# Gate sums on VectorE, low-rank gate and meta scores in column groups, six loads moved to SyncE

## Chip, cores and metric

One Trainium2 chip, 8 cores. Each core computes one of the 8 sequences; the cores exchange nothing. The metric is the device time of the slowest core in microseconds. TensorE (PE) multiplies, VectorE (DVE) and ScalarE (ACT) read its results from the PSUM banks, GpSimd (POOL) raises variances to the power -1/2 and issues casting DMAs, SyncE (SP) issues the other DMAs.

## The reference

A layer on x of 8 x 4096 x 1024 (f32) with 16 learned meta tokens ahead of each sequence:

```python
h = layer_norm(concat(meta, x))
q_s, k_s, v_s, q_g, k_g, v_g, r_g, g_lr = split(h @ w_in + b_in)   # 512,128,128,256,256,512,512,16
o_s = sliding_window_gqa(q_s, k_s, v_s, sinks)     # 8 heads, 2 kv heads, window 128, meta tokens always visible
gate_logit = g_lr @ w_gate_lr2 + b_gate_lr2        # rank 16 -> 256 channels
log_g = log_sigmoid(gate_logit) / 16
o_g = chunked_gla(q_g, k_g, v_g, log_g)            # needs running sums of log_g over the tokens of a chunk
o_g = rms_norm(o_g) * silu(r_g)
h = layer_norm(ALPHA * h + concat(o_s, o_g) @ w_out)
h = layer_norm(ALPHA * h + swiglu(h))              # 1024 -> 2816 -> 1024
```

## The kernel before

A core works through 8 blocks of 512 tokens (4 tiles of 128). All instructions follow from one list of steps (kind, block, index); each engine walks the whole list and emits its own part of each step, so the list is the order of every queue, the DMA queues among them. Semaphores tie the parts together. `FIRST` is the hand-set list for block 0's projections and attention up to the front of block 1; `step_order` builds the rest: while block b goes through its gate and up matmuls (`gg`, `gp`: halves) and down matmuls (`dn`), block b+1 goes through its front (`front_steps`: k, vs, q, gl, lg, sp, cu, qg, kg, vg, rg), its tiles (`tile_steps`) and its norms. The last norms of block b-1 (n2, m2) are strewn over the front, one after each step. `bank_plan` gives the steps other than gg, gp and dn the four PSUM banks 0 to 3, the longest free first; block 0's scores use banks 4 to 7.

The steps that the change touches:
- **vs, gl, lg, sp, cu** (gates). vs multiplies each tile of tokens by 144 columns (128 of v, 16 of the low-rank gate; weights in WVG), tokens on partitions. ScalarE copies the 16 columns to GLT (L934), gl turns them round with four f32 matmuls against an identity (L666), ScalarE copies the result to GLR, lg multiplies it by WG2 with tokens on partitions (L677), ScalarE takes Exp and Ln (L953, L960), and cu forms the running sums over each tile of 128 tokens as four f32 matmuls per half against the triangle TRI (L689), with channels on partitions again. ScalarE turns the sums into factors (EBL, EB1, EB2; L975 to L977), by which VectorE scales qg and kg as it takes them from PSUM (L1163, L1171).
- **sc** (scores), per tile and kv head k: a matmul for the tile's own keys (L804), one for the tile before (L806), one for the 16 meta keys (L807, with 128 stationary columns of which 16 are used), then three Exps on ScalarE.
- **sp of block 0** also issues six loads on ScalarE's queue, four of w_out (L963) and two of norm vectors (L965); W_OUT's second half is made of them by ScalarE in rg of block 0 (L1008).
- **o, am, pv**: squares of the gated output go to SQJ, which lies in GE, L1020; OSB has two slots.

In block 0 the meta tokens have matmuls of their own in several steps (L696: their gate sums; L739: their state). Weights come as f32 in block 0: POOL casts them to bf16 on the way in, SyncE stores them to DRAM copies (wi_s, gu_s, wd_s), from which later blocks load them into five to nine slots.

Of the kernel before, what the change touches and what calls it, by code (L numbers as in the profile page):

```python
# [27 lines left out]
C_TRI, C_Q, C_K, C_QG, C_KG, C_GLR, C_GN, C_SINK, C_NH, C_EPS, C_ID = 0, 128, 136, 138, 140, 142, 143, 144, 152, 156, 160  # L28
NC32 = 288
# [60 lines left out]
def end_steps(b, nblk, dn):  # L90
# [70 lines left out]
CHUNK = {"k": lambda i: ("wi", 0), "vg": lambda i: ("wi", 1 + i), "qg": lambda i: ("wi", 3),  # L161
# [58 lines left out]
def bank_plan(order):  # L220
# [3 lines left out]
    for n, step in enumerate(order):  # L224
        kind, b, i = step
        k = NBANK.get(kind, 0)
        if b == 0 and kind in ("sc", "pv", "op"):
            banks[step] = {"sc": [4, 5, 6], "pv": [7], "op": [4 + 2 * (i % 2), 5 + 2 * (i % 2)]}[kind]
# [26 lines left out]
def build(nblk):  # L255
# [7 lines left out]
    w_vg = di("w_vg", [128, 1152])  # L263
# [31 lines left out]
    with ExitStack() as es:  # L295
# [3 lines left out]
        WVG = sb("WVG", [128, 8, 144], BF16)  # L299
# [32 lines left out]
        OSB = sb("OSB", [128, 2, TB], BF16)  # L332
        OT = [sb(f"OT{i}", [128, 8, 128], BF16) for i in range(2)]
        SS = sb("SS", [128, 2, 4], F32)
# [17 lines left out]
        VGM = HM[0:16, 1456:1712].bitcast(BF16)  # L352
        LNR = [TOK[8 + m][0:1, :] for m in range(2)]
        ONE = TOK[10][0:1, 0:128]
        GLT = OGB[:, 0:512].bitcast(F32)
        SQJ = GE[:, 0, :].bitcast(BF16)
        GLRM = HM[0:32, 1712:1728]
        IDF = C32[:, C_ID:C_ID + 128]
        IDB = C16[:, B_ID:B_ID + 128]
        TRI = C32[:, C_TRI:C_TRI + 128]  # L360
# [993 lines left out]
```

## Time and profile before

| | us |
|---|---|
| median of 3 runs | 1542.56 (1539.03 to 1543.17) |
| the profiled execution | 1540.13 |
| its span on the slowest core | 1538.6 |
| TensorE busy | 1471.3 (96%) |
| VectorE busy | 975.0 (63%) |
| ScalarE busy | 553.7 (36%) |
| GpSimd busy | 233.1 (15%) |

Busy is the time in which at least one instruction of the engine runs. Matmuls overlap, so a group's mean duration is longer than its distance from one to the next: 128x512 matmuls last 379 ns and start every 215 ns. An f32 matmul leaves two records. A few matmul records are missing from the trace (a row with x7 stands for eight).

### The profile page before, as it was taken

The page shows a single profiled execution, that of the slowest core. Times are in us where ns is not written, and L with a number is a line of the kernel's source. Part 1 is how long each engine was busy: PE and PEld are TensorE (multiplying, and loading weights), DVE is VectorE, ACT ScalarE, POOL GpSimd, SP SyncE. Part 2 cuts the span into 40 slices and gives each one's busy share as a digit, 9 for nine tenths or more (in the row PEclk, how much of TensorE's full clock was granted, in tenths as well). Part 3 has the DMA queues.
Part 4 walks back from the last instruction along what each step waited for, and adds up shares of the span by engine and source line. Part 5 has one row for each costly group of instructions (what it writes and reads, how often), then busy time and mean ns, then how long its engine had stood idle before and what let it go on. Part 6 is the DMA issues. An engine that isn't in the chain of part 4 may idle for free.

```text
span 1538.6 us, 27100 instructions; the slowest of 8 cores (1531.9 to 1538.6 us)
## 1 busy us (share of the span) xinstructions
PE 1471.3 (96%) x8996; PEld 799.8 (52%) x9162; DVE 975.0 (63%) x1736; ACT 553.7 (36%) x1066; POOL 233.1 (15%) x241
## 2 busy tenths in 40 slices
PE   4878999989999999999999999999999999999997
PEld 2545655546554564556545565455655456544443
DVE  6387466665676756667576666667567675762735
ACT  3276433333333523334333333335233343331110
POOL 4021111320111200112011111012011120110201
PEclk9979999999999999999999999999999999999999
DMA  9881799976433463335533355334633354234652
GB/s 179 232 215 60 151 219 216 196 192 218 155 104 123 168 206 107 110 127 182 192 100 109 129 192 179 110 110 164 198 127 108 117 187 138 102 110 143 197 167 110
DMA packets 65571, 236.47 MB, mean 154 GB/s; under 512 B 7294, under 2 KB 7678, under 8 KB 65304
## 3 DMA queue, kind: packets, MB, share of 16 engines
q1 hardware_dynamic: 54204, 193.79, 39.0%
q0 software_dynamic: 10368, 37.79, 12.2%
q10 hardware_dynamic: 864, 3.15, 0.7%
q8 instruction: 78, 1.28, 0.3%
q14 instruction: 57, 0.47, 0.1%
HBM read 219.26 MB, written 38.54 MB: 168 GB/s over the span
## 4 chain that ended last, share of the span: by engine, by line
PE 88%; DMA 4%; issue 3%; DVE 3%; ACT 1%; POOL 1%; ACTq 0%; SPq 0%; DVEq 0%; POOLq 0%
PE PB L608 61%; PE PB L849 16%; DMA wd_s<-WS 2%; PE PB L638 1%; PE PB L804 1%; PE PB L806 1%; PE PB L807 1%; PE PB L689 1%; DMA WS<-w_fd 1%; PE PB L677 1%; DVE LNS L1056 1%; PE PB L820 1%; PE PB L823 0%; DVE TOK L1073 0%; PE PB L779 0%
## 5 line engine op out<-in xcount | busy, mean ns | idle before, releaser
L608 PE MATMUL PB<-HT,WS 128*128 128x512 bf16 x3091 | 714.6, 379 | 10.9 <-DMA WS<-gu_s 2.5
L608 PEld LDWEIGHTS PB<-HT,WS 128*128 128x128 bf16 x3200 | 306.7, 98 | 344.3 <-issue 6.0
L849 PE MATMUL PB<-WS,AT 128*128 128x512 bf16 x1291 | 294.8, 379 | 2.8 <-DMA WS<-w_fd 0.2
L556 POOL TENSOR_TENSOR LNS<-LNS,C 128x1 f32<-128x1 f32 (+1 forms) x97 | 140.5, 1449 | 899.2 <-DVE LNS L1060 899.1
L1044 ACT ACTIVATE SGF<-PB 128x512 f32<-128x512 f32 x176 | 105.0, 597 | 365.0 <-PE PB L608 342.2
L1277 DVE SCALAR_TENSOR_TENSOR SGF<-SGF,PB 128x512 f32<-128x512 f32 x176 | 120.6, 685 | 164.9 <-ACT SGF L1044 163.9
L849 PEld LDWEIGHTS PB<-WS,AT 128*128 128x128 bf16 x1328 | 127.3, 98 | 148.4 <-issue 4.9
L1285 DVE SCALAR_TENSOR_TENSOR AT<-SGF,PB 128x512 bf16<-128x512 f32 x176 | 120.2, 683 | 41.7 <-PE PB L608 38.9
L1073 DVE SCALAR_TENSOR_TENSOR TOK<-TOK,LNS,LNC 128x1024 f32<-128x1024 f32 x95 | 121.7, 1282 | 31.0 <-POOL LNS L556 31.0
L908 ACT ACTIVATE HT<-PB 128x1024 bf16<-128x1024 bf16 x64 | 64.6, 1022 | 178.4 <-PE PB L638 178.4
L1063 DVE SCALAR_TENSOR_TENSOR TOK<-TOK,LNS,LNC 128x1024 f32<-128x1024 f32 x96 | 122.5, 1276 | 0.0
L608 PE MATMUL PB<-W_OUT,OT 128*128 128x512 bf16 x501 | 115.6, 381 | 2.1 <-ACT PT L1033 0.9
L608 PE MATMUL PB<-WS,HT 128*128 128x256 bf16 x896 | 102.8, 275 | 0.0
L1302 DVE SCALAR_TENSOR_TENSOR TOK<-TOK,PB 128x512 f32<-128x512 f32 x60 | 37.2, 682 | 95.8 <-PE PB L849 95.8
L608 PEld LDWEIGHTS PB<-WS,HT 128*128 128x128 bf16 x896 | 88.1, 99 | 15.1 <-issue 0.4
L1272 DVE SCALAR_TENSOR_TENSOR TOK<-TOK,PB 128x512 f32<-128x512 f32 x64 | 43.9, 687 | 73.7 <-PE PB L608 73.4
L608 PEld LDWEIGHTS PB<-W_OUT,OT 128*128 128x128 bf16 x512 | 50.1, 98 | 61.9 <-issue 4.3
L891 ACT ACTIVATE HB<-TOK 128x1024 bf16<-128x1024 f32 x64 | 66.5, 1050 | 35.8 <-DVE TOK L1073 35.8
L1033 ACT ACTIVATE PT<-PB 128x512 bf16<-128x512 f32 x64 | 38.0, 594 | 113.2 <-PE PB L804 109.7
L1055 DVE BATCH_NORM_STATS2 LNS<-TOK 128x6 f32<-128x512 f32 x92 | 63.4, 689 | 5.6 <-DVE TOK L1272 5.2
L1056 DVE BATCH_NORM_STATS2 LNS<-TOK 128x6 f32<-128x512 f32 x96 | 64.9, 676 | 0.4
L638 PE MATMUL PB<-C,HB 128*128 128x128 bf16 x512 | 40.1, 226 | 15.4 <-ACT HB L891 15.4
(157 smaller groups left out, 1470.1 us busy)
## 6 DMA issues: line engine op xcount, KB each, us to landing
WS<-gu_s SPq DMA_DIRECT2D x154, 512.0 KB, 3.5
WS<-wd_s SPq DMA_DIRECT2D x77, 512.0 KB, 3.3
WS<-wi_s SPq DMA_DIRECT2D x51, 512.0 KB, 4.6
TOK<-x SPq DMA_DIRECT2D x32, 512.0 KB, 8.6
out<-TOK POOLq DMA_DIRECT2D x28, 512.0 KB, 4.4
WS<-w_gu POOLq DMA_DIRECT2D x15, 512.0 KB, 12.9
gu_s<-WS SPq DMA_DIRECT2D x15, 512.0 KB, 12.8
WS<-w_fd POOLq DMA_DIRECT2D x11, 512.0 KB, 11.7
```

The source lines that it names most:

```text
L556: pool.tensor_tensor(out=L[:, 14:15], in0=L[:, 14:15], in1=C32[0:L.shape[0], C_NH:C_NH + 1], op=ALU.pow).then_inc(g_rs, 1)
L608: ins = pe.matmul(o, lhsT=l, rhs=r, start=(idx == 0), stop=(idx == n - 1))
L849: ins = pe.matmul(PB[own + j][:, :], lhsT=AT[:, fc, j * 128:(j + 1) * 128], rhs=W[:, w0:w0 + 512], start=(fc == 0), stop=(fc == NFC - 1))
L891: act.activation(out=HB[n % 2][:], in_=TOK[tok(b, i)][:], func=AF.Copy).then_inc(a_hb, 1)
L908: act.activation(out=dst[:, :, i * 128:(i + 1) * 128], in_=PH[bk[0]].rearrange("p (k t) -> p k t", k=8), func=AF.Copy).then_inc(a_ht, 1)
L1044: act.activation(out=SGF[i % 2][:], in_=PB[4 if i % 2 == 0 else 6][:, :], func=AF.Tanh, scale=0.5).then_inc(a_sg, 1)
L1055: dve.bn_stats(out=L[:, 0:6], in_=t[:, 0:512])
L1056: dve.bn_stats(out=L[:, 6:12], in_=t[:, 512:1024]).then_inc(d_ls, 1)
L1063: dve.scalar_tensor_tensor(out=t, in0=t, scalar=L[:, 12:13], in1=LNC[0:P, gain, :], op0=ALU.subtract, op1=ALU.mult).then_inc(d_lt, 1)
L1073: dve.scalar_tensor_tensor(out=t, in0=t, scalar=L[:, 14:15], in1=LNC[0:P, gain + 1, :], op0=ALU.mult, op1=ALU.add).then_inc(d_lo, 1)
L1277: dve.scalar_tensor_tensor(out=SGF[i % 2][:], in0=SGF[i % 2][:], scalar=1.0, in1=PB[4 + 2 * (i % 2)][:, :], op0=ALU.add, op1=ALU.mult).the ...
L1285: dve.scalar_tensor_tensor(out=AT[:, i, :], in0=SGF[i % 2][:], scalar=0.5, in1=PB[5 + 2 * (i % 2)][:, :], op0=ALU.mult, op1=ALU.mult).then ...
```

## The change

- **gl** multiplies HT0 by the 16 gate columns (WGL, channel-major) directly: eight bf16 matmuls with 32 stationary columns and 512 moving ones, the eight slices of the contraction spread over four column groups of the array, two rounds. The four partial sums stand in four groups of partitions; lg adds them, since WG2 repeats its 16 rows four times. ScalarE copies all 128 rows to GLR, with a scale that is 0 in unused rows.
- **vs** has 128 columns, in one bank, with weights from the second half of chunk wi 0, which is now loaded whole (512 KB instead of 256 KB); the two copies to GLT are gone.
- **lg** puts channels on partitions: one f32 matmul of 512 columns per half instead of two of 256.
- **cu** has no matmul left but for the meta tokens; VectorE makes the running sums, four scans of 128 columns per half, in place in GE.
- **sc**: the meta scores of both kv heads come in the step of k = 0, two matmuls of 32 stationary columns in two column groups of one bank.
- **sp of block 0**: the six loads are issued by SyncE.
- SQJ has memory of its own, OSB four slots; some waits go (ScalarE's o for VectorE's rg), am waits for kg. `front_steps` puts gl ahead of q, and `FIRST` is a new list.

```diff
-    s = [(("k", b, 0), 1.8), (("vs", b, 0), 2.0), (("q", b, 0), 1.8), (("gl", b, 0), 0.5), (("q", b, 1), 1.8)]
+    s = [(("k", b, 0), 1.8), (("vs", b, 0), 2.0), (("gl", b, 0), 1.8), (("q", b, 0), 1.8), (("q", b, 1), 1.8)]
     s += [(("lg", b, 0), 1.0), (("lg", b, 1), 1.0), (("sp", b, 0), 0.0), (("q", b, 2), 1.8), (("q", b, 3), 1.8)]
-    s += [(("cu", b, 0), 1.0), (("cu", b, 1), 1.0)]
+    s += [(("cu", b, 0), 0.0), (("cu", b, 1), 0.0)]
@@ FIRST (its first four lines)
-        ln00 c000 t000 m000 ln01 ln02 m001 c001 c002 c003 xl10 ln03 m002 m003 t001 xl11 t002 t003 ml00 lo00 km00 vs00 gl00
-        xl12 xl13 k00 lg00 lg01 sp00 vg00 cu00 cu01 vg01 qg00 kg00 qg01 kg01 am00 ln10 ln11 q00 rg00 kt00 rg01 q01 q02 m010
-        q03 ln12 ln13 sc00 mk00 c010 m011 o00 sc01 pv00 kt01 am01 m012 og00 sc02 mk01 o01 pv01 mk02 c011 t010 am02 m013 ot00
-        pv02 sc03 kt02 mk03 og01 c012 op00 pv03 t011 n100 o02 mk04 sc04 ot01 kt03 am03 m100 sc05 t012 mk05 pv04 og02 op01 sc06
+        xl10 c000 ln00 t000 ln01 c001 t001 m000 m001 c002 xl11 ln02 c003 ln03 xl12 t002 t003 m002 m003 ml00 lo00 km00 gl00
+        lg00 vs00 xl13 lg01 k00 sp00 cu00 kg00 vg00 qg00 cu01 qg01 vg01 kg01 ln10 m010 q00 ln11 q01 q02 ln12 rg00 kt00 am00
+        rg01 m011 ln13 mk00 q03 o00 am01 sc00 kt01 sc01 c010 pv00 c011 sc02 am02 mk01 mk02 o01 sc03 og00 kt02 pv01 t010 ot00
+        mk03 m012 og01 t011 pv02 c012 c013 am03 o02 m013 pv03 op00 n100 sc04 t012 ot01 sc05 mk04 pv04 t013 c100 m100 mk05 og02
...
+        ONES = C32[:, C_MSK:C_MSK + 1].broadcast_to([128, 128])
+        GC = [GE[:, 2 * i:2 * i + 2, :].rearrange("p a b -> p (a b)").rearrange("p (j t) -> p j t", j=4) for i in range(2)]
@@ sync
-                n = 1024 if (c.name, c.i) == ("wi", 0) else 2048
-                sp.dma_start(out=WSV[c.slot][:, 0:n], in_=src[:, 0:n]).then_inc(m_ws[c.slot], 16)
+                sp.dma_start(out=WSV[c.slot], in_=src).then_inc(m_ws[c.slot], 16)
...
+                elif kind == "sp" and b == 0:
+                    on.wait_ge(a_ln, 4)
+                    for m in range(4):
+                        sp.dma_start(out=WOF[m][:], in_=w_out[1, :, m * 1024:(m + 1) * 1024]).then_inc(m_wof, 16)
+                    for m in range(2, 4):
+                        sp.dma_start(out=LNC[:, m, :], in_=lnv[m].partition_broadcast(128)).then_inc(m_lnc, 16)
@@ tensor
                 elif kind == "vs":
-                    on.wait_ge(m_wgl, 16)
-                    for m in range(2):
-                        o = bank(bk[m], d_vs, 2 * b + m + 1)
-                        for j in range(2):
-                            ins = mm_group(o[:, j * 144:(j + 1) * 144],
-                                           [(HT0[:, kk, (2 * m + j) * 128:(2 * m + j + 1) * 128], WVG[:, kk, :]) for kk in range(8)])
-                        ins.then_inc(p_vs, 1)
+                    W = weights(step)
+                    o = bank(bk[0], d_vs, b + 1)
+                    for j in range(4):
+                        ins = mm_group(o[:, j * 128:(j + 1) * 128],
+                                       [(HT0[:, kk, j * 128:(j + 1) * 128], W[:, kk * 256 + 128:kk * 256 + 256]) for kk in range(8)])
+                    ins.then_inc(p_vs, 1)
...
                 elif kind == "gl":
-                    on.wait_ge(a_glt, 2 * b + 2)
                     o = bank(bk[0], a_glr, b + 1)
-                    for j in range(4):
-                        ins = pe.matmul(o[:, j * 128:(j + 1) * 128], lhsT=GLT[:, j * 16:j * 16 + 128], rhs=IDF, start=True, stop=True)
+                    for r in range(2):
+                        for g in range(4):
+                            kk = 4 * r + g
+                            ins = pe.matmul(o[32 * g:32 * g + 32, :], lhsT=WGL[:, kk * 16:kk * 16 + 32], rhs=HT0[:, kk, :], start=(r == 0),
+                                            stop=(r == 1))
                     ins.then_inc(p_gl, 1)
...
                 elif kind == "lg":
-                    for m in range(2):
-                        ins = pe.matmul(o[:, m * 256:(m + 1) * 256], lhsT=GLR[:, (2 * i + m) * 128:(2 * i + m + 1) * 128],
-                                        rhs=WG2[:, :], start=True, stop=True)
-                    ins.then_inc(p_lg, 1)
+                    pe.matmul(o[:, :], lhsT=WG2[:, i * 128:(i + 1) * 128], rhs=GLR[:, :], start=True, stop=True).then_inc(p_lg, 1)
...
-                elif kind == "cu":
-                    on.wait_ge(a_sp, b + 1)
-                    o = bank(bk[0], a_cu, 2 * b + i + 1)
-                    for j in range(4):
-                        ins = pe.matmul(o[:, j * 128:(j + 1) * 128], lhsT=GE[:, j, i * 128:(i + 1) * 128], rhs=TRI,
-                                        start=True, stop=True)
-                    ins.then_inc(p_cu, 1)
...
                 elif kind == "sc":
-                    met = bank(bk[2], a_ptm, n + 1)
-                    pe.matmul(met[:, :], lhsT=KMF[:, 32 * t + 16 * k:32 * t + 16 * k + 128], rhs=qv, start=True, stop=True).then_inc(p_sc, 1)
+                    if k == 0:
+                        met = bank(bk[2], a_ptm, n + 2)
+                        for h in range(2):
+                            ins = pe.matmul(met[32 * h:32 * h + 32, :], lhsT=KMF[:, 32 * t + 16 * h:32 * t + 16 * h + 32],
+                                            rhs=QST[:, 4 * h:4 * h + 4, j * 128:(j + 1) * 128], start=True, stop=True)
+                        ins.then_inc(p_sc, 1)
@@ scalar
-                        for m in range(4):
-                            act.dma_start(out=WOF[m][:], in_=w_out[1, :, m * 1024:(m + 1) * 1024]).then_inc(m_wof, 16)
-                        for m in range(2, 4):
-                            act.dma_start(out=LNC[:, m, :], in_=lnv[m].partition_broadcast(128)).then_inc(m_lnc, 16)
...
                 elif kind == "cu":
-                    on.wait_ge(p_cu, 2 * b + i + 1)
+                    on.wait_ge(d_cs, 2 * b + i + 1)
...
@@ vector
+                elif kind == "cu":
+                    on.wait_ge(m_c32, 16)
+                    on.wait_ge(a_sp, b + 1)
+                    for j in range(4):
+                        ins = dve.tensor_tensor_scan(out=GC[i][:, j, :], data0=ONES, data1=GC[i][:, j, :], initial=0.0, op0=ALU.mult, op1=ALU.add)
+                    ins.then_inc(d_cs, 1)
```

## Rows read from the trace of the kernel before

**Rows 1.** The page's busy shares of the engines.

```profile
PE 1471.3 (96%) x8996; PEld 799.8 (52%) x9162; DVE 975.0 (63%) x1736; ACT 553.7 (36%) x1066; POOL 233.1 (15%) x241
```

**Rows 2.** Windows: length, busy us (x instructions) by engine, clock, DMA share, GB/s.

```profile
33.00:55.50 22.50, 17.19 (x137) 13.92 (x137) 4.32 (x14) 7.10 (x15) 0.00 (x0) 1.00 1.00 192
90.00:135.00 45.00, 32.19 (x280) 19.62 (x284) 37.25 (x86) 29.12 (x71) 12.38 (x15) 0.81 0.50 113
290.00:340.00 50.00, 45.01 (x273) 23.59 (x276) 30.64 (x50) 17.42 (x22) 11.52 (x11) 1.00 0.77 181
340.00:1500.00 1160.00, 1152.09 (x6964) 619.30 (x7094) 741.97 (x1305) 408.13 (x790) 153.30 (x145) 1.00 0.45 147
```

**Rows 3.** Timeline of the start: start us, duration us, engine, line.

```profile
44.25 5.87 ACTq L963 DMA_DIRECT2D TOK<-w_out  x1
...
48.75 4.42 SPq L494 DMA_DIRECT2D TOK<-x  x4
...
55.52 0.88 PE L696 MATMUL PB<-C,HT 16*128 16x16 f32 x4 [5.18 <-ACT HT L967]
...
56.34 4.99 PE L608 MATMUL PB<-WS,HT 128*128 128x256 bf16 x32
...
81.33 4.27 ACT L1008 ACTIVATE W_OUT<-TOK,C 128x1024 bf16<-128x1024 f32 x4
```

**Rows 4.** Timeline of TensorE at the front of blocks 3 and 4.

```profile
519.50 1.05 PE L666 MATMUL PB<-C,OGB 128*128 128x128 f32 x8
520.39 3.62 PE L608 MATMUL PB<-HT,WS 128*128 128x512 bf16 x16
...
530.75 1.95 PE L689 MATMUL PB<-C,GE 128*128 128x128 f32 x16
532.53 8.80 PE L608 MATMUL PB<-HT,WS 128*128 128x512 bf16 x39
541.17 3.66 PE L608 MATMUL PB<-WS,HT 128*128 128x256 bf16 x32
...
712.16 1.95 PE L689 MATMUL PB<-C,GE 128*128 128x128 f32 x16
```

**Rows 5.** Groups of VectorE by form: count, busy us, mean ns, idle before.

```profile
L1073 DVE SCALAR_TENSOR_TENSOR TOK<-TOK,LNS,LNC 128x1024 f32<-128x1024 f32 x95 | 121.7, 1282 | 31.0 <-POOL LNS L556 31.0
L1277 DVE SCALAR_TENSOR_TENSOR SGF<-SGF,PB 128x512 f32<-128x512 f32 x176 | 120.6, 685 | 164.9 <-ACT SGF L1044 163.9
...
L1265 DVE TENSOR_TENSOR OSB<-PB,RDEN 128x256 bf16<-128x256 f32 x64 | 27.2, 425 | 7.0 <-DVE RDEN L1262 0.5
...
L1229 DVE SCALAR_TENSOR_TENSOR U<-U,EBL,PB 128x128 f32<-128x128 f32 x64 | 19.2, 340 | 0.0
```

**Rows 6.** Timeline of VectorE at the front of block 3.

```profile
535.02 3.06 DVE L1163 SCALAR_TENSOR_TENSOR QTZ<-PB,C,G 64x512 bf16<-64x512 f32 x4
```

**Rows 7.** Timeline of TensorE, v of block 1 and a transposition.

```profile
138.84 2.16 PE L608 MATMUL PB<-WVG,HT 128*128 128x144 bf16 x32
140.84 0.61 PE L638 MATMUL PB<-C,HB 128*128 128x128 bf16 x8
141.28 3.62 PE L608 MATMUL PB<-W_OUT,OT 128*128 128x512 bf16 x15
```

**Rows 8.** Timeline of TensorE, two score matmuls of block 1.

```profile
267.60 0.38 PE L806 MATMUL PB<-QST,KST 128*128 128x512 bf16 x1
267.82 0.38 PE L807 MATMUL PB<-QST,KMT 128*128 128x512 bf16 x1
```

**Rows 9.** Timeline of TensorE around the half-array matmuls of L739.

```profile
76.25 0.27 PE L608 MATMUL PB<-AT,HT 128*128 128x256 bf16 x1
76.45 0.30 PE L739 MATMUL PB<-HT 16*64 16x128 bf16 x4
76.68 0.29 PE L746 MATMUL PB<-C,KTT 128*128 128x128 bf16 x2
```

**Rows 10.** DMA issues: count, KB each, median us from issue to landing.

```profile
TOK<-w_out ACTq DMA_DIRECT2D x4, 512.0 KB, 13.6
```

More of the change, by code:

```diff
@@ L225, in bank_plan @@
         kind, b, i = step
-        k = NBANK.get(kind, 0)
+        k = NBANK.get(kind, 0) - (i % 2 if kind == "sc" else 0)
         if b == 0 and kind in ("sc", "pv", "op"):
-            banks[step] = {"sc": [4, 5, 6], "pv": [7], "op": [4 + 2 * (i % 2), 5 + 2 * (i % 2)]}[kind]
+            banks[step] = {"sc": [4, 5, 6][:3 - i % 2], "pv": [7], "op": [4 + 2 * (i % 2), 5 + 2 * (i % 2)]}[kind]
             continue
@@ L331, in build @@
         OGB = sb("OGB", [128, TB], BF16)
-        OSB = sb("OSB", [128, 2, TB], BF16)
+        OSB = sb("OSB", [128, 4, TB], BF16)
         OT = [sb(f"OT{i}", [128, 8, 128], BF16) for i in range(2)]
+        SQJ = sb("SQJ", [128, TB], BF16)
         SS = sb("SS", [128, 2, 4], F32)
@@ L507, in _ @@
                     on.wait_ge(m_wc[c], 16)
[L508 to L510 removed]
+                    sp.dma_start(out=wi_s[c], in_=WS[c][:] if c < NS else WX[c - NS]).then_inc(m_wb[c], 16)
                     kept.append(c)
@@ L643, in _ @@
                     o = bank(bk[0], a_k, 2 * b + 2)
-                    mm_group(o[:, :], [(W[:, kk * 128:kk * 128 + 128], HT0[:, kk, :]) for kk in range(8)]).then_inc(p_k, 1)
+                    mm_group(o[:, :], [(W[:, kk * 256:kk * 256 + 128], HT0[:, kk, :]) for kk in range(8)]).then_inc(p_k, 1)
                 elif kind == "km":
@@ new lines, in _ @@
+                    o = bank(bk[0], d_vs, b + 1)
[3 more added lines that the diff above has]
+                    ins.then_inc(p_vs, 1)
+                    if b == 0:
+                        o = bank(bk[1], d_meta, D_META["vs"])
+                        mm_group(o[0:16, 0:128], [(HMT[:, kk, :], W[:, kk * 256 + 128:kk * 256 + 256])
+                                                  for kk in range(8)]).then_inc(p_meta, 1)
+                elif kind == "gl":
+                    on.wait_ge(m_wgl, 16)
+                    on.wait_ge(g_set, 5)
+                    o = bank(bk[0], a_glr, b + 1)
+                    for r in range(2):
[3 more added lines that the diff above has]
+                                            stop=(r == 1))
@@ L669, in _ @@
                         o = bank(bk[1], a_meta, A_META["gl"])
-                        mm_group(o[0:16, 0:16], [(WVG[:, kk, 128:144], HMT[:, kk, :]) for kk in range(8)]).then_inc(p_meta, 1)
+                        mm_group(o[0:16, 0:16], [(WGL[:, kk * 16:kk * 16 + 16], HMT[:, kk, :]) for kk in range(8)]).then_inc(p_meta, 1)
                 elif kind == "lg":
@@ L683, in _ @@
                         pe.matmul(o[0:16, 0:256], lhsT=GLRM[:, :], rhs=WG2[0:32, :], start=True, stop=True).then_inc(p_meta, 1)
[L684 removed]
+                elif kind == "cu" and b == 0 and i == 1:
                     on.wait_ge(m_c32, 16)
[L686 to L698 removed]
+                    on.wait_ge(a_meta, A_META["sp"])
+                    o = bank(bk[0], a_meta, A_META["cu"])
+                    for p in range(2):
+                        ins = pe.matmul(o[:, p * 16:(p + 1) * 16], lhsT=GEM[:, p * 128:(p + 1) * 128], rhs=TRI[0:16, :],
+                                    start=True, stop=True)
+                    ins.then_inc(p_meta, 1)
                 elif kind == "q":
@@ L778, in _ @@
                     for h in range(4):
-                        pe.transpose(out=PH[bk[0]][:, h * 128:(h + 1) * 128], in_=OSB[:, i % 2, h * 128:(h + 1) * 128], identity=IDB)
+                        pe.transpose(out=PH[bk[0]][:, h * 128:(h + 1) * 128], in_=OSB[:, i, h * 128:(h + 1) * 128], identity=IDB)
                     for h in range(4):
@@ L1036, in _ @@
                         act.activation(out=PT[k][:, 1, :], in_=PB[bk[1]][:, :], func=AF.Exp).then_inc(a_pt, 1)
-                    on.wait_ge(p_sc, ns + (3 if t > 0 else 2))
-                    on.wait_ge(d_set, NDSET)
-                    act.activation(out=PTM[0:16, k, :], in_=PB[bk[2]][0:16, :], func=AF.Exp).then_inc(a_ptm, 1)
+                    if k == 0:
+                        on.wait_ge(p_sc, ns + (3 if t > 0 else 2))
+                        on.wait_ge(d_set, NDSET)
+                        for h in range(2):
+                            on.wait_ge(p_pv, n - 1 + h)
+                            act.activation(out=PTM[0:16, h, :], in_=PB[bk[2]][32 * h:32 * h + 16, :], func=AF.Exp).then_inc(a_ptm, 1)
                 elif kind == "gg":
@@ L1336, in lay_out @@
     wg2 = np.zeros((128, 256), np.float32)
-    wg2[0:16] = f("w_gate_lr2")[0]
+    for g in range(4):
+        wg2[32 * g:32 * g + 16] = f("w_gate_lr2")[0]
+        c32[32 * g:32 * g + 16, C_GLS] = 1.0
     wg2[16] = f("b_gate_lr2")[0]
```

137 lines of the change are left out of this document (54 added, 83 removed).

## The prediction, made before the changed kernel was run

> **What bounds the kernel now.** I read the page's busy shares first: TensorE is busy 96% of the span [rows 1]. Then the windows by stage: from 340 to 1500 us (blocks 2 to 7) it is busy 1152.09 of 1160 us at full clock, with VectorE at 64%; from 90 to 135 us (the attention of block 0) only 32.19 of 45 us at a granted clock of 0.81, with VectorE at 83%; from 290 to 340 us 45.01 of 50 us [rows 2]. So there are three kinds of time: blocks 2 to 7, where what leaves TensorE leaves the span as long as no wait takes its place; a stretch that hangs on the weights' DMAs (290 to 340 us); and the start, where chains over several engines decide. Third, the timeline of the start: one wait of TensorE is 5.2 us long, the meta-token sums (L696) behind ScalarE's L967, and ScalarE stands there because it is issuing DMAs since 44.25 us [rows 3]. Only changes to TensorE's stream, to VectorE's queue at the front of a block and to the start can move the end.
>
> **Running sums.** Step cu issues 8 f32 matmuls a block, 16 records, from 530.75 to the next matmul at 532.53: 1.78 us [rows 4]. They go, and nothing of TensorE stands in their place: -1.78 us a block. In their place VectorE gets 8 scans of 128 columns a block. The trace has no scan. An ordinary operation on 128 columns takes 0.34 us, on 256 columns 0.425 us, on 512 0.685 us [rows 5]. Below 0.34 us nothing speaks for a gain; a running sum whose every element waits for the last may take as long as 256 or 512 columns. I take 0.42 us (the 256 row, since a multiply and an add are two dependent operations), bounds 0.30 us (19.2 us for 64 on 128 columns, back to back) and 0.68 us.
>
> The Trainium skill ("DVE: opcode table, instruction layouts, handler registers and perf-mode slots", section Datapath and trigger behaviour) says that the built-in scan "runs at half throughput"; by it an estimate would be the 256-column price too. No row here shows a scan.
>
> What waits for them: ScalarE's three exponentials of each half now start behind the scans, VectorE's qg evacuation (L1163) behind those, and behind that the PSUM bank that TensorE needs for vg. The four banks go in turn, so vg's two banks are those of qg 0 and 1. In this profile QTZ starts at 535.02 us and takes 3.06 us for four parts [rows 6]; vg starts at 541.17 [rows 4]. Afterwards vg is ready 2.2 us earlier (next paragraph's sum), at 539.0. VectorE starts to scan at 535.0; at 0.30 us it is done at 537.4, at 0.42 at 538.4; then QTZ of half 0 (1.53 us) is over at 538.9 to 539.9. The wait is thus 0 to 0.9 us a block; I take 0.4. It is hidden as long as 8 scans stay under 2.5 us; beyond that each microsecond of scans costs one. At 0.68 us a scan: 5.4 - 2.5 = 2.9 us a block.
>
> **Gate logits.** v loses its 16 extra columns: 32 matmuls of 144 columns take 2.00 us (138.84 to 140.84), matmuls of 128 columns 0.44/8 = 0.055 us each (140.84 to 141.28) [rows 7], so 32 take 1.76: -0.24 us. The transposition gl was 8 f32 records, 519.50 to 520.39, 0.89 us [rows 4]. It becomes 8 bf16 matmuls of 512 columns, each 0.215 us alone (267.60 to 267.82) [rows 8], in four groups of 32 columns. Do groups run beside one another? The four small matmuls of L739 go alternately to the two halves of the array: 0.30 us from first start to last end with 0.226 us for one, so four starts within 0.07 us, where 0.055 each would need 0.17. They do. But the whole, from the start of the last full matmul before (76.25, whose 256 columns need 0.107) to the next full one at 76.68, leaves 0.32 us for work worth 0.11: about 0.1 us is lost at each change of the array's division [rows 9]. gl then costs 2 x 0.215 + 0.2 + some issue = 0.7 us: -0.2 us; bounds 0.45 (all free) and 1.93 us (one after another plus changes). lg has the same f32 columns in half as many matmuls: 0.
>
> The Trainium skill ("TensorEngine Tiling (Array Packing)", section Key Properties) says a change of tiling mode drains the engine while different tiles work in parallel, which speaks against short groups such as these. The trace agrees (the 0.1 us above); without that drain the sum would be lower by 0.2 us for each group.
>
> **Meta scores.** Per tile of 128 tokens two matmuls of 0.215 us become one pair in column groups: 0.215 + 0.2. That is -0.43 + 0.42 = 0. Bounds: -0.215 us a tile if the changes cost nothing, +0.2 if the pair doesn't overlap; with 4 tiles a block and 8 blocks -6.9 to +6.4 us. ScalarE keeps its two PTM activations a tile. Second OSB pair, own SQJ, fewer waits in ScalarE's o step: no such wait stands in TensorE's steady stream, 0. The wait of am for kg: kg is evacuated long before, 0. Chunk wi 0 is loaded with 512 instead of 256 KB: 1.8 MB more in all, at a DMA share of 0.45 in the steady part [rows 2]: 0.
>
> **Steady sum.** A block: -1.78 - 0.24 - 0.2 + 0.4 = -1.8 us; six blocks (2 to 7): -10.9 us. Block 1's front lies ahead of the DMA-bound stretch (0.77 busy over 290 to 340 us, TensorE waiting 5 us) and its gain is given back there: 0, bound -2.2.
>
> **Start.** The six loads leave ScalarE. It then doesn't hold L967, and L696 doesn't wait: -5.2 us; and vg 1, which ran from 56.34 with 4.99 us for 32 matmuls against 3.66 us of a later vg, keeps its pace: -1.3 [rows 3, 4]. cu goes: -1.8. v: -0.2. The new order lets VectorE take the second tile's statistics before the first's last step: its early idle time shrinks by some 0.8 us, all of it on the chain of norms. Against it lg now stands right behind gl and waits for ScalarE's copy: +1.2. Sum -8.1. What is late next is the chain of layer norms and scores from 90 to 135 us, 12.8 us of TensorE idle [rows 2]; the new list there may win or lose; I take -2, bounds -8 and +5. SyncE issues the six loads behind the x loads, whose issues run from 48.75 to 53.2, so about 10 us later than ScalarE began (44.25). Behind them on SyncE are the stores of wi_s; their slots are next loaded tens of us later, 0. But their user, ScalarE's scaling of W_OUT, was at 81.33 and would now be at 72; w_out took 13.6 us to land [rows 3, 10], so the last lands near 58 + 13.6 = 72: +1, bounds 0 and +4. Start: -9, bounds -16 and 0.
>
> **Total.** -10.9 - 9 = -20 us. The profiled execution took 1540.13 us (span 1538.6 plus 1.5), 2.4 us under the median 1542.56 of the three runs; minus 20 these give 1520.1 and 1522.6. I predict 1521.
>
> **Rivals.** (a) Column groups neither overlap nor change freely: gl 1.93 instead of 0.7 (+1.2 x 8 = 9.8), meta scores +6.4: +16, 1537. Against it: L739's starts. 0.07. (b) The division changes cost nothing in a long stream and the scans hide: -6.9 - 0.25 x 8 - 0.4 x 6 = -11: 1510. For it: the price of a change was read off one small group only. 0.13. (c) The start gains nothing, because the DMAs and the chain 90 to 135 us take it back: 1530. DMA is busy without a break from 33 to 55.5 us [rows 2], and the weights come no sooner. 0.14. (d) Scans of 0.55 to 0.7 us: a wait of 1.9 to 3.1 us a block at vg, 0.4 of it counted, 6 x 2.1 = +13: 1534. 0.1. (e) The other side: scans that feed each element back cost more than any row on 128 columns. The wait (8 s - 2.5) must reach the 22.4 us that the rest wins plus 4.6, that is 4.5 us in each of six blocks: from s = 0.87 us on. At the 1.28 us of 1024 columns [rows 5] it is 7.7 x 6 = 46 us: 1564. VectorE's share of 64% leaves it little cover at the front of a block. 0.05. That the change doesn't do what it says is covered by (a).
>
> **Numbers.** Forecast 0.51, own range 1515 to 1528. The range 1509 to 1536 leaves out (e) and the outer halves of (a), (b) and (d). 0.3% is 4.6 us, about what can be told from no change, so faster means under 1538: the forecast, (b), (c), 0.07 of (d) and 0.03 of (a): 0.88; within it the rest of (a) and (d), 0.07; slower (e), 0.05.
>
> **What would show it.** No L689 on 128x128, in blocks 2 to 7 a distance between equal points of two blocks of 179.6 us, 1.8 less than from 530.75 to 712.16 [rows 4]; a scan row near 0.42 us; a wait of TensorE on QTZ or KTT under 1 us a block; L608's gl matmuls with four starts in under 0.1 us; L696 without its 5.2 us wait; TensorE's sum of waits at 290 to 340 us a little higher. I am wrong if TensorE waits for VectorE at vg by over 2 us a block, if the pair of meta matmuls takes over 0.6 us, or if the point 340 us is reached less than 5 us earlier.

## The result and the profile after

The changed kernel takes 1523.95 us (median of four runs, 1522.87 to 1524.57) against 1541.53 us of the kernel before on the same chip (1539.03 to 1543.17): ratio 0.9888, 95% interval 0.9876 to 0.9901. 1521 was predicted. The slowest core's span went from 1538.6 to 1523.0 us, 15.6 us less. All medians here leave out executions in which the cores of one die ran at a lowered clock and took longer. The total was 3 us off, and that it was so near is luck: it is the sum of two errors that nearly cancel, as the comparison of equal points shows.

The page of the changed kernel, its busy shares:

```profile
PE 1459.8 (96%) x9002; PEld 760.9 (50%) x9002; DVE 993.7 (65%) x1799; ACT 559.3 (37%) x1050; POOL 233.3 (15%) x242
```

TensorE's sums of the two pages [rows 1] can't be subtracted, since some of the matmul records of before are missing. The start of lg can stand for the same point of every block. Before, on the slowest core, it is at 341.83 us in block 2, 523.84 in block 3 and 1249.58 in block 7. The timeline of TensorE of the changed kernel has, in the same blocks:

```profile
328.64 1.88 PE L683 MATMUL PB<-GLR,WG 128*128 128x512 f32 x4
...
502.47 1.95 PE L612 MATMUL PB<-WS,HT 128*128 128x128 bf16 x32
504.35 0.61 PE L672 MATMUL PB<-HT,WGL 128*32 128x512 bf16 x8
504.90 5.35 PE L612 MATMUL PB<-HT,WS 128*128 128x512 bf16 x24
510.09 1.88 PE L683 MATMUL PB<-GLR,WG 128*128 128x512 f32 x4
511.81 13.98 PE L612 MATMUL PB<-HT,WS 128*128 128x512 bf16 x64
527.07 3.65 PE L612 MATMUL PB<-WS,HT 128*128 128x256 bf16 x32 [1.29 <-DVE QTZ L1157]
...
743.89 0.38 PE L801 MATMUL PB<-QST,KST 128*128 128x512 bf16 x1
744.10 0.38 PE L803 MATMUL PB<-QST,KST 128*128 128x512 bf16 x1
744.41 0.39 PE L807 MATMUL PB<-QST,KMT 128*32 128x512 bf16 x2
744.74 1.47 PE L612 MATMUL PB<-HT,WS 128*128 128x512 bf16 x6
...
1233.73 1.88 PE L683 MATMUL PB<-GLR,WG 128*128 128x512 f32 x4
```

So 13.2 us are won by block 2 (341.83 - 328.64), only 2.7 us in the five blocks from there to block 7 (907.75 against 905.09 us, some 0.5 a block where 1.8 was predicted), and the rest after it is 0.3 us longer (289.02 against 289.27): 13.2 + 2.7 - 0.3 = 15.6. The steady part lost two thirds of what it was to give, the start gave half as much again. What stands in the place of the steady gain is in TensorE's waits:

```profile
PE PB L612 <- DVE QTZ L1157: 7.2, 5, 1.7
PE PB L612 <- DMA WS<-gu_s: 5.2, 2, 3.3
...
PE PB L851 <- DVE AT L1279: 2.5, 7, 0.6
...
PE PB L612 <- ACT KHZ L1001: 1.6, 1, 1.6
```

Columns: total us, times, longest. The first line is vg waiting for the bank that VectorE's qg evacuation frees. The third is a second wait for VectorE, 0.31 us once in each steady block, ahead of down matmuls that need AT; the kernel before has no such wait there. VectorE at the front of block 3:

```profile
520.69 1.28 DVE L1063 SCALAR_TENSOR_TENSOR TOK<-TOK,LNS,LNC 128x1024 f32<-128x1024 f32 x1 [0.60 <-POOL LNS L560]
521.89 0.68 DVE L1271 SCALAR_TENSOR_TENSOR SGF<-SGF,PB 128x512 f32<-128x512 f32 x1
522.49 2.63 DVE L1149 TENSOR_TENSOR_SCAN GE<-C,GE 128x128 f32<-128x128 f32 x8
525.41 3.06 DVE L1157 SCALAR_TENSOR_TENSOR QTZ<-PB,C,G 64x512 bf16<-64x512 f32 x4 [0.29 <-ACT G L965]
```

Eight scans take 2.63 us. The groups by form (count, busy us, mean ns, idle before) give the scan and the two matmuls in column groups:

```profile
L1149 DVE TENSOR_TENSOR_SCAN GE<-C,GE 128x128 f32<-128x128 f32 x64 | 21.2, 402 | 6.2 <-ACT GE L952 6.2
L807 PE MATMUL PB<-QST,KMT 128*32 128x512 bf16 x64 | 12.8, 396 | 0.0
L672 PE MATMUL PB<-HT,WGL 128*32 128x512 bf16 x64 | 5.3, 413 | 0.0
```

The windows that answer to [rows 2]:

```profile
33.00:55.50 22.50, 21.38 (x138) 13.62 (x139) 7.45 (x17) 7.06 (x15) 0.00 (x0) 1.00 1.01 212
90.00:135.00 45.00, 36.99 (x342) 21.57 (x340) 38.21 (x87) 31.47 (x65) 8.67 (x10) 0.99 0.54 125
290.00:340.00 50.00, 43.11 (x236) 20.30 (x235) 33.06 (x52) 20.55 (x26) 12.49 (x12) 0.97 0.77 215
340.00:1500.00 1160.00, 1150.95 (x6999) 595.39 (x6998) 750.60 (x1346) 402.57 (x768) 148.71 (x141) 1.00 0.45 146
```

TensorE is busy 4.2 us more in the first stretch and 4.8 us more in the attention of block 0. The granted clock differs there as well: 0.81 before and 0.99 after on the slowest cores (0.81 to 0.94 and 0.92 to 1.00 over the eight). The meta-token sums no longer wait:

```profile
51.55 0.61 PE L693 MATMUL PB<-C,HT 16*128 16x16 f32 x4
```

### The profile page after: what moved, and what is told of

Read it like the earlier page. It is cut to its first block, busy times and chain, and to the rows that moved or that the text cites. A ratio compares the mean times of both kernels' runs of the same rounds, so it can differ in the third digit from the quotient of the medians.

```text
span 1523.0 us, 26897 instructions; the slowest of 8 cores (1518.8 to 1523.0 us)
## 1 busy us (share of the span) xinstructions
PE 1459.8 (96%) x9002; PEld 760.9 (50%) x9002; DVE 993.7 (65%) x1799; ACT 559.3 (37%) x1050; POOL 233.3 (15%) x242
## 4 chain that ended last, share of the span: by engine, by line
PE 76%; DVE 10%; issue 5%; DMA 4%; POOL 2%; ACT 1%; DVEq 1%; SPq 0%; POOLq 0%; ACTq 0%
PE PB L612 52%; PE PB L851 16%; DMA wd_s<-WS 2%; POOL LNS L560 2%; DVE LNS L1046 1%; PE PB L642 1%; DVE LNS L1045 1%; DVE AT L1279 1%; DVE TOK L1063 1%; DVE SGF L1271 1%; PE PB L801 1%; DMA WS<-w_fd 1%; PE PB L803 1%; PE PB L807 1%; DVE OGB L1239 1%
## 5 line engine op out<-in xcount | busy, mean ns | idle before, releaser
L612 PE MATMUL PB<-HT,WS 128*128 128x512 bf16 x3216 | 732.1, 380 | 6.8 <-DMA WS<-gu_s 5.2
L851 PE MATMUL PB<-WS,AT 128*128 128x512 bf16 x1328 | 298.1, 379 | 2.8 <-DVE AT L1279 2.5
L612 PE MATMUL PB<-WS,HT 128*128 128x256 bf16 (+1 forms) x1152 | 118.7, 263 | 7.2 <-DVE QTZ L1157 7.2
L612 PEld LDWEIGHTS PB<-WS,HT 128*128 128x128 bf16 x1152 | 103.8, 99 | 25.8 <-issue 10.7
L981 ACT ACTIVATE QST<-PB,C 64x512 bf16<-64x512 f32 x64 | 43.6, 682 | 25.4 <-PE PB L612 24.3
```

Source lines behind the costliest of these rows:

```text
L612: ins = pe.matmul(o, lhsT=l, rhs=r, start=(idx == 0), stop=(idx == n - 1))
L851: ins = pe.matmul(PB[own + j][:, :], lhsT=AT[:, fc, j * 128:(j + 1) * 128], rhs=W[:, w0:w0 + 512], start=(fc == 0), stop=(fc == NFC - 1))
```

## The experiments

Two questions: where the steady gain went, and which part of the change made the start gain. Points of the start are given as medians over the eight cores of the time at which block 2 reaches lg: 340.7 us before, 326.75 after. Of e5 and of e9 there is one time each, so they have no interval.

### Where the steady gain went

Theory Q: VectorE's queue ahead of the scans is the previous block's last layer norm; it reaches the scans 1.2 us later after lg than it reached the evacuation before, and with 2.63 us of scans and 0.29 us of waiting for ScalarE that is the wait at vg. Rival S: the scans themselves, or ScalarE's exponentials behind them, are too long.

**e1_late_norm.** The changed kernel; the last layer norm of the block before goes behind kg's second half.

```diff
-            order += norms[:1]
-            norms = norms[1:]
+            if len(norms) > 2 or step[0] in ("vg", "rg") or (step[0] == "kg" and step[2] == 1):
+                order += norms[:1]
+                norms = norms[1:]
```

> The changed kernel with one edit: the last of the four norms of the block before (n2, m2 of tile 3) stands behind kg of half 1 instead of ahead of the scans; the work is the same. Theory Q (VectorE's queue: norms and 2.6 us of scans stand ahead of the qg evacuation, so that TensorE waits 1.4 us for a bank at vg in each block, and 0.3 us for AT later): both waits go, 6 blocks x 1.7 = -10 us against the changed kernel, near 1514 us, distance between equal points of two blocks 179.1 us instead of 180.8. Rival W (the wait is the latency of the chain Ln, scan, Exp, whatever stands ahead): under 3 us gained. Rival S (the later norm makes the store and SyncE's x loads late, weights behind them wait): slower than the changed kernel, waits of TensorE on weights.

Measured: 1515.58 us, ratio 0.9835 (0.9821 to 0.985), 8.4 us less than the changed kernel. TensorE's timeline has no wait ahead of vg now:

```profile
508.97 1.88 PE L684 MATMUL PB<-GLR,WG 128*128 128x512 f32 x4
510.69 13.98 PE L613 MATMUL PB<-HT,WS 128*128 128x512 bf16 x64
524.50 3.66 PE L613 MATMUL PB<-WS,HT 128*128 128x256 bf16 x32
```

The distance from one block to the next, the pitch, is 179.38 us from block 3 on, where the changed kernel has 180.82 and the kernel before 181.41. VectorE starts the scans 9.19 us after lg (518.16 in the line below), not 12.40:

```profile
518.16 2.63 DVE L1150 TENSOR_TENSOR_SCAN GE<-C,GE 128x128 f32<-128x128 f32 x8
521.08 3.06 DVE L1158 SCALAR_TENSOR_TENSOR QTZ<-PB,C,G 64x512 bf16<-64x512 f32 x4 [0.29 <-ACT G L966]
```

The scans are as long as in the changed kernel, and TensorE no longer waits for them: the place in VectorE's queue decided. The shorter wait for AT, which the expectation also saw going, stays (0.31 us a block; e6 comes back to it).

**e2_one_scan.** The changed kernel; in blocks 1 to 7 the running sums of three of the four tiles are left out.

```diff
-                    for j in range(4):
+                    for j in range(4 if b == 0 else 1):
```

> The changed kernel with one scan per half instead of four in blocks 1 to 7: the running sums of three of four tiles are left out, all else stays. Theory Q: 6 of 8 scans at 0.33 us go, 2.0 us of VectorE's queue a block, more than the 1.44 us wait: TensorE's wait at vg is gone, -1.4 to -1.7 us a block, 1514 to 1516 us. Rival W' (the norms alone are late, scans or not): under 3 us gained.

Measured: 1518.43 us, ratio 0.9855 (0.984 to 0.987).

```profile
521.57 0.73 DVE L1149 TENSOR_TENSOR_SCAN GE<-C,GE 128x128 f32<-128x128 f32 x2
523.54 3.06 DVE L1157 SCALAR_TENSOR_TENSOR QTZ<-PB,C,G 64x512 bf16<-64x512 f32 x4 [1.24 <-ACT G L965]
```

The scans are 1.90 us shorter, but the evacuation starts only 0.95 us earlier after lg (14.37 us against 15.32), because it now waits 1.24 us for ScalarE's exponentials, and TensorE still waits 0.33 us. Leaving out three quarters of the scans takes away 0.96 us of a wait of 1.29, since ScalarE takes their place; moving the norm takes away all of it and keeps every scan. S is right in part, as the scans do stand on the path, but the norm ahead of them is what can go.

**e7_gl_one_group.** e1, with gl's eight matmuls one after another in a single column group. It asks whether the four groups of gl run beside one another.

```diff
-                    for r in range(2):
-                        for g in range(4):
-                            kk = 4 * r + g
-                            ins = pe.matmul(o[32 * g:32 * g + 32, :], ...
+                    for kk in range(8):
+                        ins = pe.matmul(o[0:32, :], lhsT=WGL[:, kk * 16:kk * 16 + 32], rhs=HT0[:, kk, :], start=(kk == 0), stop=(kk == 7))
```

> The kernel with the late norm (e1_late_norm) with all eight gl matmuls in one column group, one after another, accumulating into one bank quarter; the result is the same. Theory O (the four groups overlap): gl grows from 0.55 us to 8 x 0.215 + 0.1 = 1.8 us, +1.3 us a block, +8 to +10 us, near 1525. Rival N (the groups don't overlap, or gl isn't on the path): no change.

Measured: 1525.18 us, ratio 0.987 (0.9796 to 0.9945, a wide interval). The pitch of the blocks is the sharper measure, as it varies by a few hundredths of a microsecond only: 180.66 us, 1.28 more than e1.

```profile
505.94 1.90 PE L671 MATMUL PB<-HT,WGL 128*32 128x512 bf16 x8
508.00 5.13 PE L613 MATMUL PB<-HT,WS 128*128 128x512 bf16 x23 [0.16 <-issue]
```

Four groups: 0.55 us from 504.35 to 504.90. One group: 1.28 more, that is 1.83 us (the 0.16 us ahead of the second line is the place of a missing record, x23 for 24). In the changed kernel's trace the four matmuls of a round start within 0.01 us (504.350 to 504.360). They run beside one another.

**e6_meta_full.** e1, with the meta scores as before the change: one full-width matmul for each head.

```diff
-                    if k == 0:
-                        met = bank(bk[2], a_ptm, n + 2)
-                        for h in range(2):
-                            ins = pe.matmul(met[32 * h:32 * h + 32, :], ...
+                    met = bank(bk[2], a_ptm, n + 1)
+                    pe.matmul(met[:, :], lhsT=KMF[:, 32 * t + 16 * k:32 * t + 16 * k + 128], rhs=qv, start=True, stop=True).then_inc(p_sc, 1)
```

> The kernel with the late norm (e1_late_norm) with the meta scores as they were: one full-width matmul of 128 stationary columns in each score step instead of a pair in two column groups in every second one. Theory P (pair = 0.215 us plus 0.1 us at each of two changes of the array's division): 0 us to within 1, distance between equal points of two blocks the same to 0.1 us. Rival F (changes are free): +0.2 us a tile, +0.9 us a block, +6.9 us in all.

Measured: 1512.08 us, ratio 0.9786 (0.9712 to 0.986). The pitch is 179.17 us, 0.21 less than e1's. It isn't the pair that costs them. The step of k = 0 takes 0.85 us with the pair (743.89 to 744.74) and 0.65 without, the step of k = 1 0.43 and 0.65; with the pair that is 1.28 us a tile and without it 1.30. Lines one and two are e6's step of k = 0, three and four e1's of k = 1:

```profile
736.98 0.38 PE L802 MATMUL PB<-QST,KST 128*128 128x512 bf16 x1
737.63 3.62 PE L613 MATMUL PB<-HT,WS 128*128 128x512 bf16 x16
...
753.96 0.38 PE L802 MATMUL PB<-QST,KST 128*128 128x512 bf16 x1
754.39 1.89 PE L613 MATMUL PB<-HT,WS 128*128 128x512 bf16 x8
```

So two matmuls side by side save 0.43 us of full-width work a tile, cost 0.215, and lose the rest at the two changes. The 0.21 us a block are from the wait for AT, which is gone in e6. With TensorE's instructions of one block laid side by side (block 4, core 1), the eight down matmuls behind that wait are the only other place that differs. In block 4 of the slowest cores, e6 first, then e1:

```profile
804.39 2.14 PE L848 MATMUL PB<-WS,AT 128*128 128x512 bf16 x8
...
807.27 1.46 PE L852 MATMUL PB<-WS,AT 128*128 128x512 bf16 x6
809.04 0.59 PE L852 MATMUL PB<-WS,AT 128*128 128x512 bf16 x2 [0.31 <-DVE AT L1280]
```

From the first of them to the next matmul are 1.98 us (to 806.37) and 2.20 (to 809.47). The wait comes and goes with the meta scores of both heads standing in the step of k = 0; by which path is not shown.

e6's time is 3.5 us under e1's, and six blocks of 0.21 give 1.3 of it. The rest lies in the start, where the executions scatter: in the profiled ones block 2 reaches lg at 324.0 us against 327.2.

### What made the start gain

**e5_before_sp.** The kernel before, its six loads issued by SyncE instead of ScalarE.

```diff
+                elif kind == "sp" and b == 0:
+                    on.wait_ge(a_ln, 4)
+                    for m in range(4):
+                        sp.dma_start(out=WOF[m][:], ...
-                        for m in range(4):
-                            act.dma_start(out=WOF[m][:], ...
```

> The kernel before with one part of the change: the six loads of w_out and the norm vectors are issued by SyncE behind its x loads. Theory A (in the old list the issue time on ScalarE holds the meta sums and with them TensorE): L696 no longer waits 5.2 us, vg 1 keeps full pace; lg of block 1 comes 5 to 7 us earlier; of that up to half is given back in the DMA-bound stretch 290 to 340 us, so -3 to -6 us, 1535 to 1538. Rival D (the DMAs there take it all back): under 1 us. Rival W (w_out lands too late for W_OUT): a wait of ScalarE on the loads and no gain.

Measured: 1532.95 us, a single time, against 1540.05 of the kernel before on the same chip. Block 2 reaches lg at 332.8 us, 7.9 earlier than before, and L696's wait is gone.

**e4_old_list.** The changed kernel with the old `FIRST`, mended only where the new steps need it.

```diff
-        xl10 c000 ln00 t000 ln01 c001 t001 m000 m001 c002 xl11 ...
+        ln00 c000 t000 m000 ln01 ln02 m001 c001 c002 c003 xl10 ...
```

> The changed kernel with the old list FIRST, in which only the last part is altered (gp of 1, sp, cu ahead of qg in block 1, since the sums now stand on VectorE). Theory A (loads and sums off TensorE are the start's gain, the list is worth what lies between the predicted -8.1 and the measured -12.9): +3 to +6 us, 1527 to 1530. Rival B (the list is the start's gain): +8 us or more. Rival C: no difference over 1 us.

Measured: 1526.42 us, ratio 0.9908 (0.9893 to 0.9923). Block 2 at 329.1 us. Added in this order, the 14.0 us of the start split so: the loads 7.9 (340.7 to 332.8), then all of the change but the list 3.7 (to 329.1; the matmuls that are gone, but also the other banks, waits and buffers), then the new list 2.4 (to 326.75). In another order the parts have other sizes, as e3 and e8 show.

The granted clock is a rival for a part of this. Up to block 2's lg TensorE's clock stands at the lower of its two levels (1.2 GHz, not 2.4) for 20.5 us before, 18.8 in e5, 17.1 in e4 and 13.7 after (medians of the eight cores; 17.1 to 23.9 before, 10.2 to 17.1 after). A microsecond at the lower level costs at most half a microsecond of work, so by an estimate from these times at most 3.4 of the 14.0 us, and at most 1.7 of the list's 2.4, are the clock's. How much of it the change brings about and how much is scatter was not tested.

**e3_act_loads.** The changed kernel, its six loads back on ScalarE.

```diff
-                elif kind == "sp" and b == 0:
-                    on.wait_ge(a_ln, 4)
-                    for m in range(4):
-                        sp.dma_start(out=WOF[m][:], ...
+                        for m in range(4):
+                            act.dma_start(out=WOF[m][:], ...
```

> The changed kernel with the six loads of w_out and the norm vectors issued by ScalarE again. Theory A (the issue time on ScalarE was what held the start): ScalarE is held about 10 us behind its Ln, and now all its factors of half 0 stand behind it too, so the start is 6 to 10 us longer: 1530 to 1534 us. Rival L (in the new list enough of TensorE's work lies between): less than 3 us, 1524 to 1527.

Measured: 1523.55 us, ratio 0.9887 (0.9868 to 0.9907): no difference to the changed kernel. The same move that gives 7.9 us in the kernel before gives nothing here. ScalarE's queue on core 0:

```profile
45.32 0.38 ACTq L949 DMA_DIRECT2D TOK<-w_out  x1
46.04 0.88 ACTq L949 DMA_DIRECT2D TOK<-w_out  x2
46.95 0.64 ACTq L949 DMA_DIRECT2D TOK<-w_out  x1
47.62 3.36 ACTq L951 DMA_DIRECT2D LNC<-lnv  x2
```

The first issue took 5.87 us before [rows 3], 4.6 to 6.8 us over the eight cores, and takes 0.38 here on every core, although it comes at nearly the same time.

**e8_old_list_act.** Is it the new list that hides the loads? The changed kernel with both: the old list (e4) and the loads on ScalarE (e3).

> The changed kernel with both the old list FIRST (last part altered as in e4_old_list) and the six loads issued by ScalarE. Theory I (list and loads cover for each other: the new list has work of TensorE where ScalarE issues, the old one has not): +5 to +9 us against the changed kernel, more than the sum of the two alone (e4_old_list +3, e3_act_loads +1). Rival J (they add up): +3 to +4 us.

Measured: 1526.19 us, ratio 0.9899 (0.9851 to 0.9947), the same as e4; block 2 at 328.8. The first issue takes 0.38 us again, at 41.5 to 42.9 us. So it isn't the list. And e8 is the kernel before with all of the change but the loads and the list: that part alone brings block 2 11.9 us forward (340.7 to 328.8). The 7.9 us of e5 and these 11.9 are in large part the same microseconds, as each of the two takes the long issue away.

**e9_before_act_early.** The kernel before; ScalarE issues the same six loads some 11 us earlier, in its km step.

```diff
                 elif kind == "km":
+                    for m in range(4):
+                        act.dma_start(out=WOF[m][:], ...
```

> The kernel before with ScalarE's six load issues moved from its sp step to its km step of block 0, ahead of the wait there, some 5 to 10 us earlier. In the kernel before, the first of them holds ScalarE for 5.4 to 6.4 us on every core, in e3 and e8 for 0.38 us. Theory A (something at that moment holds the issue, as the DMA engines are busy without a break from 33 to 55 us): the first issue is short if it comes early enough, or its long one ends at the same time, about 50 us. Theory B (ScalarE stands still at that place of its own instruction stream, whatever it issues): the issues take 3 to 6 us in all where they stand now, and a wait or a stretch of 5 to 6 us stays at the sp step near 44 us. Theory C (the first use of this queue in this program costs it): the first issue takes 5.4 to 6.4 us at its new, earlier place. Where the stall leaves ScalarE before 50 us, L696's wait of 5.2 us goes and the start is 3 to 8 us shorter: 1532 to 1538 us, otherwise 1540 to 1545 us.

Measured: 1533.23 us, a single time, 6.4 us less than the kernel before on the same chip (1539.65). Block 2 reaches lg at 334.5 us, 6.2 earlier. ScalarE on core 0:

```profile
32.76 0.39 ACTq L923 DMA_DIRECT2D TOK<-w_out  x1
33.17 1.74 ACTq L923 DMA_DIRECT2D TOK<-w_out  x3
34.94 1.37 ACTq L925 DMA_DIRECT2D LNC<-lnv  x2
...
44.90 1.06 ACT L964 ACTIVATE GE<-GE 128x1024 f32<-128x1024 f32 x1
45.86 0.40 ACT L967 ACTIVATE HT<-HT 16x256 f32<-16x256 f32 x1
```

The first issue is short, and L967 follows its predecessor at once at the old place. Theory C (the first use of the queue) falls, and theory B (ScalarE stands still at that place whatever it issues) too. Theory A, that something at that moment holds an issue, agrees with e9 but not with e3, where an issue at 45.32 us is short while the DMA share of that stretch is 1 as well. What held the one issue in the kernel before stays open; that it is in none of the three other kernels that issue these loads on ScalarE is what e3, e8 and e9 show. One trait of the traces may help: on all eight cores of the kernel before, the long issue ends 0.9 to 1.2 us after the only packet that queue 14 ("instruction" in the page's list of queues) moves between 30 and 60 us, on core 0 at 49.39 against 48.15. In e3, e8 and e9 the same packet lands at 45.9 to 51.1 us, and no first issue is held. No run tests what the two have to do with each other.

### The two findings put to use

**c_best and c_after.** c_best is e6 (late norm, full-width meta scores), c_after the changed kernel, both on one chip, five rounds.

> The kernel of e6_meta_full, word for word: the changed kernel with the last norm of the block before behind kg's second half, and the meta scores of each head as full-width matmuls of 0.215 us again. If the wait of vg on the qg evacuation and the 0.2 us a block of the column pair are what the steady part lost, it is 11 to 13 us faster than c_after on the same chip, at 1511 to 1513 us, ratio to the kernel before 0.979 to 0.984. If e6's gain over e1 (3.5 us) was only the noise of its call: 1514 to 1516 us.

> The changed kernel, word for word, on the chip on which c_best runs: 1523 to 1525 us, ratio 0.987 to 0.990, whichever theory holds. It is there for the difference to c_best.

Measured: c_best 1513.10 us, ratio to before 0.9826 (0.9812 to 0.9841); c_after 1523.07 us, 0.989 (0.9873 to 0.9906); the kernel before 1539.65 us. The two edits gain 10.0 us over the changed kernel, a little under the 11 to 13 expected. The pitch, averaged from block 3 to block 7, is 179.17 us on all eight cores, against 180.90 to 180.93 of c_after; TensorE's timeline runs from lg to vg without a wait:

```profile
508.15 1.88 PE L684 MATMUL PB<-GLR,WG 128*128 128x512 f32 x4
509.87 13.98 PE L613 MATMUL PB<-HT,WS 128*128 128x512 bf16 x64
523.68 3.66 PE L613 MATMUL PB<-WS,HT 128*128 128x256 bf16 x32
```

## Why the prediction was right in sum and wrong in its parts

- **cu, -1.78 a block: right.** From lg to the point where vg could start are 15.54 us after (510.09 to 525.63, the end of the stream of 64; e1 has 15.53 from lg to vg) and 17.33 before (523.84 to 541.17): 1.79 less.
- **v, -0.24: half of it.** 32 matmuls of 128 columns take 1.88 us (502.47 to 504.35), not 1.76: -0.12. The 0.055 us came from eight transpositions [rows 7]; in the stream one takes 0.059.
- **gl, -0.2: too small.** 0.55 us against 0.89: -0.34. The prediction counted about 0.1 us at each of the two changes [rows 9] and issue on top; two rounds of 0.215 leave 0.12 us for all of it.
- **Meta scores, 0: right.** The bounds were -0.86 and +0.8 us a block; the two score steps of a tile take 1.28 us with the pair and 1.30 without, and the pair's 0.42 us are the 0.215 + 0.2 of the prediction. Changing the mode drains the engine, says the Trainium skill ("TensorEngine Tiling (Array Packing)", section Key Properties), and these steps agree: about 0.1 us passes at each side of the pair. It agrees less with gl, where both changes together cost 0.12 us at most.
- **A term that the sum left out: the wait for AT, +0.2 a block.** It isn't in the kernel before, stands in the changed kernel, in e1 and in e2, and is gone in e6 and c_best, where the meta scores are full-width matmuls in both steps.
- **The scan, 0.42 us: right in duration, 0.33 us in pitch.** 402 ns for one, eight in 2.63 us. Back to back a plain operation on 128 columns takes 0.30 us [rows 5]. The Trainium skill's "half throughput" ("DVE: opcode table, instruction layouts, handler registers and perf-mode slots", section Datapath and trigger behaviour) led to the 256-column price. By duration the scan is near it (402 ns, between 340 for 128 columns and 425 for 256), by pitch near an ordinary operation on 128.
- **The wait at vg, +0.4: the step that failed.** It is 1.44 us: 180.82 - 179.38, the pitch with it and without it (e1). Two things were wrong. The sum's own value at 0.42 us a scan was 0.9, and I took the middle of 0 to 0.9. And it let VectorE start at 535.0, the time of the evacuation before [rows 6], 11.18 us after lg; it starts at lg + 12.40. Of the 1.22 us between them, 0.46 are TensorE's: its work ahead of lg shrank by that much at v and gl, VectorE's norms didn't. Another 0.6 are the AT evacuation, which no longer falls into a gap in which VectorE waits for GpSimd. Before, it fills the gap and the norm goes on at once (first two lines); after, VectorE stands idle there (third line). The last 0.16 us are not accounted for.

```profile
527.70 0.68 DVE L1285 SCALAR_TENSOR_TENSOR AT<-SGF,PB 128x512 bf16<-128x512 f32 x1
528.38 1.28 DVE L1073 SCALAR_TENSOR_TENSOR TOK<-TOK,LNS,LNC 128x1024 f32<-128x1024 f32 x1
...
515.85 1.28 DVE L1063 SCALAR_TENSOR_TENSOR TOK<-TOK,LNS,LNC 128x1024 f32<-128x1024 f32 x1 [0.60 <-POOL LNS L560]
```

  From the later start follows the wait: 12.40 + 2.63 + 0.29 (ScalarE) + 1.53 (half the evacuation) + 0.13 of hand-over - 15.54 = 1.44. With the right start and the scans' true pitch the prediction's own sum would have given 1.4.
- **Steady sum, -1.8 a block: a third of it came.** -1.78 - 0.12 - 0.34 + 0.2 (AT) + 1.44 (vg) = -0.60; the pitch of most blocks measures 180.82 - 181.41 = -0.59, where -1.8 would have given the 179.6 that the prediction named as its sign. Without the last two -2.24: c_best's 179.17.
- **Block 1, 0: near.** The new list has 5.2 us more work ahead of block 1's lg; with that, 12.9 us are won by block 1 (155.20 - 147.49 + 5.2) and 13.2 by block 2 on the slowest cores, 13.0 and 14.0 in the medians of the eight, so block 1 kept 0.3 to 1.0 us. The waits for gu_s (5.2 us) stand in that stretch, and TensorE's 43.11 us of work there are less than before's 45.01, as predicted.
- **Start, -9: too small, 13.2 on the slowest core and 14.0 in the median.** The loads were priced at 6.5 us (5.2 of L696 and 1.3 of pace) and gave 7.9; the rest of the change without the list gave 3.7 on top, where 2.0 was counted for the matmuls of block 0; the list gave 2.4, about the 2 assumed for its tail, where 0.8 more had been put down to its norms. The sum adds these as if each were independent of the others, and e8 shows that they aren't (11.9 us for the rest of the change alone). Nor has it a term for the clock, whose share is an estimated 3.4 us at most. The wait of lg for ScalarE's copy is 1.48 us (1.2 predicted). W_OUT's scaling starts at 75.55 without a wait for w_out, so the +1 wasn't there.
- **The story of the loads was too simple.** "ScalarE stands there because it is issuing DMAs" was true of the profile, but e3 and e8 show that six issues on ScalarE cost nothing in the changed kernel. The 7.9 us hung on one issue of 5.87 us, not on ScalarE having six to make. Why that one was long stays open.
- **Of the rivals** none held whole. (b)'s half on free changes holds for gl, (a) is refuted by e7, (d) and (e) by the scan's row, (c) by the start's 13 us; but (d)'s effect, a wait at vg that takes the place of the gain, came by another way.

## What to carry to other kernels

A matmul that moves to VectorE is bought with VectorE's place in the order, not with its busy share (65% here): read what stands in its queue ahead of the new work, count from the step that triggers it, and shift everything that the change itself makes earlier on the other engine. Where a wait shows, look first for work in that queue that isn't due (a layer norm, here worth 1.44 us a block), before shortening the new work. Column groups pay where many thin matmuls follow one another; a single pair cost as much in changes as it saved here. When a long DMA issue stands on the path, try it a few microseconds earlier on the same queue before giving it to another. Parts of a change that take the same stall away can't be added: alone they gave 7.9 us (e5) and 11.9 (e8), together 11.6 (e4).

## What the runs showed of the hardware

- A scan of 128 f32 columns lasts 402 ns and follows another after 0.33 us; an ordinary operation of that width lasts 340 ns and follows after 0.30.
- Eight matmuls of 512 columns and 32 stationary columns take 0.55 us in four column groups and 1.83 us in one, both changes included. A pair in two groups between full matmuls takes 0.42 us, as much as two full-width matmuls.
- The same DMA issue on ScalarE took 4.6 to 6.8 us in one kernel, at 43.5 to 44.7 us of the run, and 0.38 to 0.39 us in three others, at 32.1 to 32.8 (e9), 41.5 to 42.9 (e8) and 42.0 to 45.3 (e3); its cause is open.
- Between the cores of one execution of the changed kernel, TensorE's clock stood at its lower level (1.2 GHz) for 10.2 to 17.1 us up to block 2's lg, which came at 325.5 to 328.6.
